# Hybrid-mixer and MoE decoder layer on 8 cores: the order of weight, gather and constant transfers is changed

## The edit

**Mixer.** `w_out` is loaded in two halves behind slab 7 (slot 5) and slab 8 (slot 6), not whole behind slab 6. The constants are split over three semaphores: the bias rows and `tri_f` at the start (`b_const_in`), `bc_ag` alone (`ag_in`), and five others (`l1_const_in`), three of which are loaded in slot 8. DVE computes the bias row in slot 3, and scales `bc_ag` in slot 7.

**Experts.** Nothing is loaded in slots 38 and 39. The first four gathers stand behind expert 7; then iteration i issues gather i+4, and one whole expert: 4, 8, 9, 10, 11 in iterations 0 to 4 and 12 to 15 in iterations 7 to 10. `w_pg` moves to iteration 12, `p16` to 18, `wpp` to 19.

**Last stage.** `yr` has 16 buffers, so no load waits for a store. SP issues all loads and then stores 4 to 15; POOL issues stores 0 to 3. ACT's scratch `sq` becomes one buffer.

```diff
@@ mixer_sync
+            eng.dma_start(out=tri_f[:], in_=tri).then_inc(sm("b_const_in"), 16)
...
                 if k == 4:
-                    ... bc_ag, bc_g1, bc_b1, wr_sb, br_sb, tri_f, cst_sb, each then_inc(sm("b_const_in"), 16)
+                    ... bc_ag then_inc(sm("ag_in"), 16); cst_sb, wr_sb then_inc(sm("l1_const_in"), 16)
+                if k == 8:
+                    ... bc_g1, bc_b1, br_sb then_inc(sm("l1_const_in"), 16)
@@ mixer_vector
-                if k == 6:
-                    eng.wait_ge(sm("b_const_in"), 176)
+                if k == 3:
+                    eng.wait_ge(sm("b_const_in"), 80)
...
+                if k == 7:
+                    eng.wait_ge(sm("ag_in"), 16)
                     seq(eng.tensor_scalar(bc_ag[:], bc_ag[:], ALPHA, None, ALU.mult, ALU.bypass))
@@ mixer_gpsimd
-                if k == 4:
-                    eng.dma_start(out=wob[:], in_=w_out_v).then_inc(sm("wob_in"), 16)
+                if k in (5, 6):
+                    hw = slice(4 * (k - 5), 4 * (k - 5) + 4)
+                    eng.dma_start(out=wob[:, hw, :], in_=w_out_v[:, hw, :]).then_inc(sm("wob_in"), 16)
...
-                if k == 38:
-                    ...
-                    for e_ in (4, 8):
-                        for part in range(3):
-                            load_expert(eng, e_, part)
-                    eng.dma_start(out=wob[:], in_=w_pg_v).then_inc(sm("w_pg_in"), 16)
-                if k == 39:
-                    full("lg", 15)
-                    for e_ in (9, 10, 11):
-                        ...
@@ experts_gpsimd
+            def weights(i):
+                for n in range(3 * i, 3 * i + 3) if i < 5 else range(3 * i - 6, 3 * i - 3) if 7 <= i < 11 else ():
+                    e_ = (4, 8, 9, 10, 11, 12, 13, 14, 15)[n // 3]
+                    if e_ == 12 and n % 3 == 0:
+                        eng.wait_ge(sm("down_done"), 12)
+                        eng.wait_ge(sm("ov_pe"), OV_PE)
+                    load_expert(eng, e_, n % 3)
...
-            gather_over(0)
             eng.memset(ybo[:], 0.0).then_inc(sm("ybo_zero"), 1)
...
             for i in range(24):
                 g, c = divmod(i, 6)
-                ... (two thirds of experts 12 to 15 at i = 8 to 13)
+                if i + 4 < 24:
+                    gather(i + 4)
+                weights(i)
+                if i == 12:
+                    eng.dma_start(out=wob[:], in_=w_pg_v).then_inc(sm("w_pg_in"), 16)
-                if i == 14:
+                if i == 18:
                     ... (p16)
-                if i == 15:
+                if i == 19:
                     ... (wpp)
-                if i + 4 < 24:
-                    gather(i + 4)
-                if c == 1 and g >= 1:
-                    scatter_over(g - 1)
+                if c == 1:
+                    if g >= 1:
+                        scatter_over(g - 1)
                     gather_over(g)
                 if i >= 1:
                     scatter(i - 1)
@@ last_sync, new last_gpsimd
-            for turn in range(TURNS):
-                ... (load y and x1 of tile `turn`, store tile `turn` - 12)
+            for g in range(16):
+                ... (wait r_done g - 3, load yr[g]; wait r_done g + 2 - NX1, load x1r of g + 1)
+            for g in range(4, 16):
+                eng.wait_ge(sm("ob_done"), g + 1)
+                eng.dma_start(out=out[g * 128:(g + 1) * 128, :], in_=yr[g][:, :]).then_inc(sm("out_done4"), 16)
+        def last_gpsimd(eng):
+            for g in range(4):
+                eng.wait_ge(sm("ob_done"), g + 1)
+                eng.dma_start(out=out[g * 128:(g + 1) * 128, :], in_=yr[g][:, :]).then_inc(sm("out_done%d" % g), 16)
@@ last_scalar
+                    eng.wait_ge(sm("sum_done"), min(g + 2, 16))       # before the square of tile g
+                    if g >= 2:
+                        eng.wait_ge(sm("var_done"), g - 1)            # before the sum of tile g
```

More of the change, by code:

```diff
@@ L362, in mixer_sync @@
                 if k == 4:
[L363 to L369 removed]
+                    eng.dma_start(out=bc_ag[:], in_=rows[:, R_LNIG:R_LNIG + 1024].partition_broadcast(128)).then_inc(sm("ag_in"), 16)
+                    eng.dma_start(out=cst_sb[:], in_=cst).then_inc(sm("l1_const_in"), 16)
+                    eng.dma_start(out=wr_sb[:], in_=w_r_v).then_inc(sm("l1_const_in"), 16)
+                if k == 8:
+                    eng.dma_start(out=bc_g1[:], in_=rows[:, R_L1G:R_L1G + 1024].partition_broadcast(128)).then_inc(sm("l1_const_in"), 16)
+                    eng.dma_start(out=bc_b1[:], in_=rows[:, R_L1B:R_L1B + 1024].partition_broadcast(128)).then_inc(sm("l1_const_in"), 16)
+                    eng.dma_start(out=br_sb[:], in_=b_r.partition_broadcast(128)).then_inc(sm("l1_const_in"), 16)
+                if k == 4:
                     eng.wait_ge(sm("zrow_done"), 1)
@@ L1344, in experts_gpsimd @@
                 gather(i)
-            gather_over(0)
             eng.memset(ybo[:], 0.0).then_inc(sm("ybo_zero"), 1)
+            for r_ in range(NRES):
+                eng.wait_ge(sm("x1_out%d" % r_), 16 * (4 if r_ == 0 else 3))
             eng.wait_ge(sm("ybo_zero"), 1)
@@ L1349, in experts_gpsimd @@
                 g, c = divmod(i, 6)
-                if i == 8:
-                    eng.wait_ge(sm("down_done"), 12)
-                    eng.wait_ge(sm("ov_pe"), OV_PE)
-                for n in range(2 * (i - 8), 2 * (i - 8) + 2) if 8 <= i < 14 else ():
-                    load_expert(eng, 12 + n // 3, n % 3)
-                if i == 14:
+                if i + 4 < 24:
[4 more added lines that the diff above has]
+                if i == 18:
                     eng.wait_ge(sm("down_done"), 24)
@@ L1418, in build_nc @@
         late = Area(nc, 178176, SBUF_SIZE)
-        yr += [late("yr%d" % i, [128, 1024], F32) for i in range(12, NYR)]
+        yr += [late("yr%d" % i, [128, 1024], F32) for i in range(12, 15)]
+        yr.append(Area(nc, hot_at, hot_at + 4096)("yr15", [128, 1024], F32))
         N3 = 3
@@ L1423, in build_nc @@
         gt = [late("gt%d" % i, [128, 1024], F32) for i in range(2)]
-        sq = [late("sq%d" % i, [128, 1024], BF16) for i in range(2)]
+        sq = Area(nc, 61440, 63488)("sq", [128, 1024], BF16)
         sum2 = late("sum2", [128, 16], F32)
@@ L1453, in last_sync @@
             eng.wait_ge(sm("y_final"), 1)
-            for turn in range(TURNS):
-                g = tile_of(turn, 0)
-                if g is not None:
-                    gr = slice(g * 128, (g + 1) * 128)
-                    if g >= NYR:
-                        eng.wait_ge(sm("out_done%d" % (g - NYR)), 16)
-                    if g >= 4:
-                        eng.wait_ge(sm("r_done"), g - 3)
-                    eng.dma_start(out=yr[g % NYR][:, :], in_=y_dram[gr, :]).then_inc(sm("rows_in%d" % (g % 4)), 16)
-                    if g >= NX1:
-                        eng.wait_ge(sm("r_done"), g - NX1 + 1)
-                        eng.dma_start(out=x1r[g % NX1][:, :], in_=x1_dram[gr, :]).then_inc(sm("res_in%d" % (g % NX1)), 16)
-                g = tile_of(turn, OB)
-                if g is not None:
-                    eng.wait_ge(sm("ob_done"), g + 1)
-                    eng.dma_start(out=out[g * 128:(g + 1) * 128, :], in_=yr[g % NYR][:, :]).then_inc(
-                        sm("out_done%d" % min(g, 4)), 16)
-            for k in range(5):
-                eng.wait_ge(sm("out_done%d" % k), 16 if k < 4 else 192)
+            for g in range(16):
+                if g >= 4:
+                    eng.wait_ge(sm("r_done"), g - 3)
+                eng.dma_start(out=yr[g][:, :], in_=y_dram[g * 128:(g + 1) * 128, :]).then_inc(sm("rows_in%d" % (g % 4)), 16)
+                if g + 1 >= NX1 and g + 1 < 16:
+                    eng.wait_ge(sm("r_done"), g + 2 - NX1)
+                    eng.dma_start(out=x1r[(g + 1) % NX1][:, :], in_=x1_dram[(g + 1) * 128:(g + 2) * 128, :]).then_inc(
+                        sm("res_in%d" % ((g + 1) % NX1)), 16)
+            for g in range(4, 16):
+                eng.wait_ge(sm("ob_done"), g + 1)
+                eng.dma_start(out=out[g * 128:(g + 1) * 128, :], in_=yr[g][:, :]).then_inc(sm("out_done4"), 16)
+            eng.wait_ge(sm("out_done4"), 192)
+        def last_gpsimd(eng):
+            for g in range(4):
+                eng.wait_ge(sm("ob_done"), g + 1)
+                eng.dma_start(out=out[g * 128:(g + 1) * 128, :], in_=yr[g][:, :]).then_inc(sm("out_done%d" % g), 16)
+            for g in range(4):
+                eng.wait_ge(sm("out_done%d" % g), 16)
         def last_tensor(eng):
@@ L1542, in last_scalar @@
                         eng.wait_ge(sm("r_tr"), g - N3 + 1)
-                    eng.copy(rb[g % N3][:], yr[g % NYR][:]).then_inc(sm("rb_done"), 1)
+                    eng.copy(rb[g % N3][:], yr[g][:]).then_inc(sm("rb_done"), 1)
                 g = tile_of(turn, RT)
@@ L1657, in _ @@
                 experts_gpsimd(eng)
+                last_gpsimd(eng)
     return nc
```

33 lines of the change are left out of this document (10 added, 23 removed).

## What the kernel has to compute

```
x = layer_norm(x)
h = x @ w_in + b_in                                   # 1024 -> 2560
a = silu(LN(conv31(a_val * sigmoid(a_gate))))         # causal depthwise, 512 channels
s = b_gate * conv3(c_gate * v)                        # 512 channels
x = LN1(alpha * x + concat(a, s) @ w_out + b_out)
g = top-1 of 4 groups;  (e1, e2) = top-2 of the group's 4 experts     # softmax weights
y = sum over e1, e2 of weight * (silu(x @ w_gate[e]) * (x @ w_up[e])) @ w_down[e]     # width 256
r = alpha * x + y
out = LN2(r + sigmoid(r @ w_pg + b_pg) * (p @ w_pp))
```

## The kernel as it stood

| | |
|---|---|
| three runs | 850.32, 866.34 and 898.28 us; median 866.34 us |
| the profiled execution | 845.76 us, of it 844.2 us the span of the slowest core (4) |
| spans of the 8 cores | 827.4 to 844.2 us |
| mean granted TensorE clock of core 4 | 0.864 of full speed |
| busy share on core 4 | PE 73%, DVE 58%, ACT 35%, POOL 15% |
| q0, its packets' share of the 16 DMA engines | 47.4% of the span |
| longest waits of PE for data | 53.8 us for `xg`, 17.3 us for `wslab` |

### One profiled run, no edit

One profiled execution on the slowest core, in us unless ns is written; L12 is line 12 of the kernel. 1 busy time (PEld: TensorE's weight loads), 2 busy tenths in 40 slices (PEclk: granted clock), 3 DMA queues, 4 the chain that ended last, 5 costly groups with the idle time before them and its releaser, 6 DMA issues.

```text
span 844.2 us, 12924 instructions; the slowest of 8 cores (827.4 to 844.2 us)
## 1 busy us (share of the span) xinstructions
PE 616.9 (73%) x3778; PEld 339.8 (40%) x3836; DVE 487.5 (58%) x1084; ACT 291.6 (35%) x454; POOL 124.8 (15%) x152
## 2 busy tenths in 40 slices
PE   0785589969976899879762029879768896798850
PEld 0453334745454654546562015435324443343320
DVE  4867638884778745788765003223211335667998
ACT  0411331245022431214220004324412534699982
POOL 2311000000000011102031102314522310000000
PEclk9988789989998899899755559999978998899995
DMA  7799969678835589679989982307999313833424
GB/s 171 159 180 172 183 159 132 126 163 208 113 57 121 136 172 169 133 163 219 198 171 176 167 175 81 107 14 137 216 252 243 118 44 122 319 105 104 172 101 174
DMA packets 78441, 129.38 MB, mean 153 GB/s; under 512 B 16374, under 2 KB 51702, under 8 KB 78234
## 3 DMA queue, kind: packets, MB, share of 16 engines
q0 software_dynamic: 49888, 67.65, 47.4%
q1 hardware_dynamic: 26170, 56.57, 21.0%
q10 hardware_dynamic: 2304, 4.20, 1.4%
HBM read 148.45 MB, written 35.91 MB: 218 GB/s over the span
## 4 chain that ended last, share of the span: by engine, by line
PE 44%; DMA 20%; DVE 19%; issue 11%; ACT 4%; DVEq 1%; SPq 1%; ACTq 0%; POOLq 0%
PE pb L427 11%; DMA xg<-xh_spill,idx 9%; PE pb L1041 8%; DMA wslab<-w_in 5%; PE pb L1065 4%; PE pb L460 3%; PE pb L462 2%; PE pb L486 2%; PE pb L1525 2%; DVE yr L1625 2%; DMA resb<-xs 2%; PE pb L1486 2%; DMA y_spill<-yb,idx 1%; DMA x1r<-x_spill 1%; DVE tc L659 1%
## 5 line engine op out<-in xcount | busy, mean ns | idle before, releaser
L427 PE MATMUL pb<-xnT,wslab 128*128 128x512 bf16 x617 | 158.1, 411 | 34.7 <-DMA wslab<-w_in 17.3
L427 PEld LDWEIGHTS pb<-xnT,wslab 128*128 128x128 bf16 x640 | 64.6, 104 | 118.4 <-issue 61.6
L1259 DVE SCALAR_TENSOR_TENSOR hid<-sg,wts,pb 128x256 bf16<-128x256 f32 x48 | 23.1, 480 | 144.6 <-ACT sg L1192 120.8
L1041 PE MATMUL pb<-wgu,xT 128*128 128x512 bf16 x376 | 95.6, 396 | 5.9 <-ACT xT L1175 1.6
L934 POOL DMA_DIRECT2D wslab<-w_in x32 | 35.1, 1098 | 290.0 <-PE pb L427 188.4
L1525 PE MATMUL pb<-wob,rT 128*128 128x512 bf16 x249 | 63.4, 398 | 0.7 <-issue 0.4
L1041 PEld LDWEIGHTS pb<-wgu,xT 128*128 128x128 bf16 x384 | 38.5, 102 | 53.4 <-issue 14.6
L1029 PE MATMUL pb<-idb,xg 128*128 128x128 bf16 x192 | 16.3, 234 | 53.8 <-DMA xg<-xh_spill,idx 53.8
L1175 ACT COPY xT<-pb 128x1024 bf16<-128x1024 bf16 x24 | 24.3, 1012 | 73.5 <-PE pb L1029 72.5
L1065 PE MATMUL pb<-wd,hT 128*128 128x512 bf16 x182 | 48.5, 392 | 1.1 <-DVE yb L1249 0.6
L569 ACT ACTIVATE sv<-pb,pps 128x512 f32<-128x512 f32 x16 | 11.0, 688 | 101.5 <-PE pb L427 101.5
(11 more groups left out here) (252 smaller groups left out, 1115.1 us busy)
## 6 DMA issues: line engine op xcount, KB each, us to landing
wgu<-w_gu POOLq DMA_DIRECT2D x32, 512.0 KB, 22.0
wslab<-w_in POOLq DMA_DIRECT2D x16, 768.0 KB, 9.3
wslab<-w_in POOLq DMA_DIRECT2D x16, 512.0 KB, 8.1
xt<-xs SPq DMA_DIRECT2D x16, 512.0 KB, 6.4
wd<-w_down POOLq DMA_DIRECT2D x16, 512.0 KB, 29.3
x1r<-x_spill SPq DMA_DIRECT2D x16, 512.0 KB, 8.2
yr<-y_spill SPq DMA_DIRECT2D x16, 512.0 KB, 5.8
out<-yr SPq DMA_DIRECT2D x16, 512.0 KB, 2.7
```

The source lines that it names most:

```text
L427: i_ = eng.matmul(b[:, :], ws[:, dc, c * 128:(c + 1) * 128], xnT[tt % 2][:, dc, :], start=dc == 0, stop=dc == 7)
L1041: i_ = eng.matmul(banks[1 + u % 2][:, :], xT[(u // 2) % 2][:, dc, :], wslot[e_ % 12][0][:, dc, :], start=dc == 0, stop=dc == 7)
```

## Expected

Core 4 set the time, with PE waiting for gathered tiles and `w_in` slabs. Core 5, then slowest, came to 830.9 - 6.0 - 9.5 - 2.0 = 813.4 us; with 1.6 and 4.6 us on top the forecast was 819 us, range 798 to 845.

## Timing with the edit

Change in run time: -3.4%.

The changed kernel takes 824.3 us (median; 820.65 to 825.07 but for one run of 877.44), beside 859.9 us (850.32 to 898.28) of the kernel before; the ratio is 0.966, 95% interval 0.959 to 0.974. The profiled execution took 823.5 us, 822.0 of it the span of core 4, which is still the slowest. The forecast was 819 us.

The account below looks back on a forecast made before the run.

Parts of the forecast that it names:

- Mixer, 9.5 us on each core: Mixer: PE's 15.05 us wait for slab 7 goes, DVE is the next limit, gain 9.5 us per core.
- The start, 34 us earlier: Experts' start on core 4: PE begins 4.9 us after the first gather in place of 38.9, 34 us earlier.
- The ledger's prices: Queue q0 in the experts: 3.5 us per third of an expert, 0.8 per gather, 1.6 per scatter.
- the sum came out 18 us lower: Experts' queue sum by the skill page's bandwidth: 2.9 us a third, some 18 us lower; the prediction kept the measured rows.
- Where the queue binds: Experts: tile 17's copies wait for scatter 14, 168.6 us of queue; last copy 206.6 us after the first gather.
- PE's own work: Experts: PE's work up to the last copy put at 157 us after the first gather, less than the queue's 206.6.
- On every core alike, and core 5 or its like the slowest: Experts: last copy 206.6 us after the first gather on all cores; core 4 gains 27.3 us, core 5 6.0.
- rival 2: Experts: POOL's in-order list holds the queue idle, 28 us added, 847 us, no change; chance 0.11.
- rival 1: Experts: scatters cost as much per MB as weights, 3.5 us each, 874 us, slower once the ledger passes 204; chance 0.07.
- Last stage, 2 us: Last stage: loads ahead of all stores cut DVE's 4.5 us wait for x1 tiles, counted as 2 us gained.
- 3 (the queue better): Queue moves a third in 3.09 us, 12.7 us less and up to 3 more in the mixer, 803 us; chance 0.10.
- 4 (the mixer fails): Mixer: slab 8 or 9 late instead of slab 7, gain lost, 829 us; chance 0.04.

Follow-up runs that it names:

- e1: Kernel before with the mixer's part of the change alone; ratio 0.987 to the kernel before, 10.7 us less.
- e9: Kernel before with only `w_out` loaded in two halves behind slabs 7 and 8; ratio 0.995 to the kernel before, 4.5 us less.
- e10: Kernel before with only the constants on three semaphores and the bias row in slot 3; ratio 0.992 to the kernel before, 7.0 us less.
- e7: Changed kernel with the scatters of tiles 0 to 14 doubled into a spare array, 15 more scatters; median 844.2 us, no ratio given.
- e2: Kernel before with the experts' part of the change alone; ratio 0.980 to the kernel before, 16.7 us less.
- e5: Changed kernel with experts 4 and 8 in slot 38, seven others spread over iterations 0 to 16, `w_pg` halved in 19 and 21; 791.3 us, ratio 0.936 to before.
- e3: Kernel before with the last stage's part of the change alone; ratio 1.0006 to the kernel before.
- e4: Changed kernel with experts 4 and 8 back in slot 38, experts 9 to 11 in iterations 0 to 2, `w_pg` in 4; 811.9 us, ratio 0.956 to before.
- e8: Changed kernel with its nine experts spread evenly over iterations 0 to 16, `w_pg` halved in 19 and 21; 801.5 us, ratio 0.946 to before.

## Review

### Why the prediction was right, and where it wasn't

- *Mixer, 9.5 us on each core (bounds 5 and 15).* e1 has 10.7 us (by its interval 7.6 to 13.9), the first gather is 9.2 us earlier in the mean of the changed kernel's cores. DVE is next, as told. But DVE released PE at 96.77 us on core 4, not 93.0. On that core PE waited 5.73 us for an earlier slab, at 48 us, where it had waited 1.58 before, and was late by some 3.5 us from there on; e1, with the same mixer, waits 2.18 us there. So it had 3.9 us left at the first gather. I treated the cores and executions as alike. The two halves nearly add up (4.5 and 7.0 us); that DVE's list and the slab ran side by side, as I had it, is right for e9 and not enough for e10.
- *The start, 34 us earlier.* Measured 35.2 (38.9 to 3.7).
- *The ledger's prices held.* Between the copies of tiles 4 and 5 of the first stop the queue moves three thirds, a gather and a scatter. That took 13.66 us on core 0 (507.48 to 521.14), 12.50 on core 4, and 10.7 to 14.1 over the eight cores, 12.8 in the mean. With my 0.8 and 1.6 a third is 3.5 us in the mean (2.8 to 3.9), the 3.5 of the ledger. A scatter is 1.5 to 1.7 us by e7, beside my 1.6. The whole ledger up to scatter 9 (27 thirds 94.5, 17 gathers 13.6, 11 scatters 17.6, SP 11.5, idle 3) is 140.2 us; on core 0 it landed 141.1 us after the first gather (599.61 - 458.5). A single core can be some 10 us off, as e2 shows with the same list.
- *By the Trainium skill (DMA: Bandwidth & Descriptors, Bandwidth)* the sum came out 18 us lower, at an estimated 2.9 us a third. The trace does not agree in the mean: 3.5 us in the first stop, with gathers and scatters between, and only core 3 comes under 2.9 (2.8).
- *Where the queue binds: this step missed.* I put the bound at scatter 14 and expected waits at the ends of groups 0, 1 and 2. The last long stop is at scatter 9, on cores 1, 2, 5 and 6 at scatter 8. From there PE works through tiles 13 to 17, and on core 0 the copy of tile 17 is due at 628.8 us, 170.3 us after the first gather. The ledger had 168.6 for scatter 14, so queue and PE come to the same time there; the 206.6 us and the measured 208.2 of core 0 agree for that reason, and not because the queue held the copies at that place. That is luck. PE's own work was put at 157 us, and e5, where the queue hardly holds it, has 168 to 171 without an overflow tile.
- *On every core alike, and core 5 or its like the slowest: this missed.* d is 200.7 to 209.2 us on seven cores, and 216.7 on core 4, where I had 206.6. The term that the rows point to is the idle time of q0, 3 us in all: core 4 has some 15 more (530 to 545 us), when POOL waits for PE ahead of gather 11 and expert 12. Scatter 9 landed 151.0 us after the first gather there, 9.9 later than on core 0, and e2 has the same (151.6 us, d 217.5). The rival is the overflow tile's own work on PE, some 12 us by e5. Cores 1, 2, 5 and 6 have such a tile too, a group later, where no expert stands behind POOL's wait. Beside the cores with none their mean d is 1.9 us less with the change and 7.3 more in e2, that of core 4 10.3 and 16.5 more. So a part can be that work. No run takes the idle time alone away, and its share is not shown. Of rival 2 this is the mechanism, on one core. Core 4 so gained 17.2 us and not 27.3, and the slowest core (822.0) is 16.6 us above my figure for core 4 and 8.6 above that for core 5. Core 5 itself did better than told: 200.7 and the mixer's 13.8 earlier give 803.7 where the sum had 813.4. The errors are of both signs, and the 819 us owe something to that. (Two sums are not exact: 815 + 4.6 is 819.6, and the 204 of rival 1 should be 203.1.)
- *Last stage, 2 us (bounds 0 and 4.5): this term was too high.* e3 says 0 (2.4 us less to 3.3 more), the stretch behind the last copy 0.1 us in e3 and 0.4 with the change; the lower bound holds. The waits were there and went, but DVE and ACT trade waits in that stage, and only 1.8 of the 4.5 us left DVE's list.
- *Rivals.* 3 (the queue better) is not borne out by the thirds. 4 (the mixer fails) is out by e1. The rule of the Trainium skill (DMA: Bandwidth & Descriptors, Rules for kernel authors) to issue a DMA early and to wait for it late spoke against taking experts 4 and 8 out of slot 38. The runs agree for these two: e4, which puts them back, comes to a ratio of 0.956 against the change's 0.966, 9 us. For the other seven and `w_pg` they don't: e5 issues them later than e4 and is faster (0.936).

### What to carry to other kernels

When loads are moved behind the first work, the wait at the start is won at once, but the bytes are a debt on the queue, and whoever waits for its last transfers pays it. So add up the queue in time order, at every place where the engine side waits for it, and put loads first where the queue is idle, then thinly over the whole stretch up to the time each is needed: here the experts' part gave 17 us (e2), the same bytes spread shortened d by 21 more (e8), and two experts in the idle queue ahead of the gathers by another 9 (e5). A load that must wait for a buffer stops an in-order issuer, and what the queue could do meanwhile is lost.
